# Causal attention in two Macaron layers: in the odd steps a rounding and two subtractions change their places

**Trace summary.** One profiled execution on the slowest core, in us unless ns is written; L12 is line 12 of the kernel. 1 busy time (PEld: TensorE's weight loads), 2 busy tenths in 40 slices (PEclk: granted clock), 3 DMA queues, 4 the chain that ended last, 5 costly groups with the idle time before them and its releaser, 6 DMA issues.

```text
span 2084.9 us, 35833 instructions
## 1 busy us (share of the span) xinstructions
PE 2070.2 (99%) x14719; PEld 1920.2 (92%) x14719; DVE 1655.4 (79%) x2476; ACT 985.0 (47%) x1491; POOL 149.8 (7%) x120
## 2 busy tenths in 40 slices
PE   9999999999999999999999999999999999999998
PEld 7999998889888889999989999988898888999998
DVE  7998887658754789898799988766696458898886
ACT  6444444446533545444454444443564345454443
POOL 0000003100120300000110000030002102000002
PEclk9999999999999999999999999999999999999999
DMA  6333323422231343333243333143233214333321
GB/s 198 102 112 93 112 87 102 136 81 97 95 111 43 91 127 112 109 110 92 72 122 112 112 107 112 55 153 102 67 117 101 81 61 132 102 112 92 112 87 57
DMA packets 268031, 212.35 MB, mean 102 GB/s; under 512 B 7422, under 2 KB 234332, under 8 KB 267868
## 3 DMA queue, kind: packets, MB, share of 16 engines
q1 hardware_dynamic: 264608, 205.55, 31.6%
q10 hardware_dynamic: 3260, 4.51, 0.8%
HBM read 207.93 MB, written 2.10 MB: 101 GB/s over the span
## 4 chain that ended last, share of the span: by engine, by line
PE 93%; DVE 5%; ACT 1%; issue 1%; DMA 0%; SPq 0%; POOL 0%; POOLq 0%; DVEq 0%; ACTq 0%
PE ps L2175 18%; PE ps L2048 13%; PE ps L2050 13%; PE ps L2049 13%; PE ps L2356 11%; PE ps L2358 11%; PE ps L2357 11%; DVE nb L1904 1%; DVE w_lo L1231 1%; ACT ex L1120 1%; DVE ex L1924 1%; DMA raw<-in_ffn_wgu_dram 0%; DVE ps L1902 0%; PE ps L2510 0%; PE ps L2701 0%
## 5 line engine op out<-in xcount | busy, mean ns | idle before, releaser
L2175 PE MATMUL ps<-hid_hi,wn_hi 128*128 128x256 f32 x1088 | 211.9, 276 | 0.0
L2175 PE MATMUL ps<-hid_lo,wn_hi 128*128 128x256 f32 x1088 | 211.8, 276 | 0.0
L2175 PE MATMUL ps<-hid_hi,wn_lo 128*128 128x256 f32 x1088 | 211.8, 276 | 0.0
L1490 DVE SCALAR_TENSOR_TENSOR h<-ps,h 128x512 f32<-128x512 f32 x224 | 153.0, 685 | 30.2 <-PE ps L2175 26.7
L692 ACT ACTIVATE w_hi<-raw 128x2048 fp32r<-128x2048 f32 x61 | 117.0, 1918 | 123.0 <-PE ps L2050 90.8
L2175 PEld LDWEIGHTS ps<-hid_lo,wn_hi 128*128 128x128 f32 x1088 | 163.9, 188 | 0.0
L2175 PEld LDWEIGHTS ps<-hid_hi,wn_hi 128*128 128x128 f32 x1088 | 163.7, 188 | 0.0
L2175 PEld LDWEIGHTS ps<-hid_hi,wn_lo 128*128 128x128 f32 x1088 | 163.7, 188 | 0.0
L2356 PE MATMUL ps<-hn_hi,form_hi 128*128 128x256 f32 x576 | 159.0, 276 | 0.0
L2358 PE MATMUL ps<-hn_hi,form_lo 128*128 128x256 f32 x576 | 159.0, 276 | 0.0
L2357 PE MATMUL ps<-hn_lo,form_hi 128*128 128x256 f32 x576 | 159.0, 276 | 0.0
(11 more groups left out here) (356 smaller groups left out, 6167.7 us busy)
## 6 DMA issues: line engine op xcount, KB each, us to landing
sraw<-in_ffn_wgu_dram SPq DMA_DIRECT2D x144, 512.0 KB, 4.9
raw<-in_ffn_wd_dram SPq DMA_DIRECT2D x48, 512.0 KB, 3.8
raw<-in_ffn_wd_dram SPq DMA_DIRECT2D x80, 256.0 KB, 4.0
raw<-in_w_in_dram SPq DMA_DIRECT2D x40, 512.0 KB, 4.4
raw<-in_cross_wkv_dram SPq DMA_DIRECT2D x32, 512.0 KB, 4.3
raw<-in_ffn_wgu_dram SPq DMA_DIRECT2D x30, 512.0 KB, 4.8
raw<-in_w_out_dram SPq DMA_DIRECT2D x16, 512.0 KB, 3.9
raw<-in_cross_wq_dram SPq DMA_DIRECT2D x16, 512.0 KB, 3.9
```

Of the source, the lines that this page charges most:

```text
L1490: dve.scalar_tensor_tensor(out=h[:, m, :], in0=ps[:, down_bank(c, m), :], scalar=0.5, in1=h[:, m, :], op0=ALU.mult, op1=ALU.add).then_inc( ...
L2175: last = pe.matmul(ps[:, bank, c], w, src[:, b, c], start=opens, stop=stop and n == 2, skip_group_check=half == 1)
```

**Starting point.**

| what | value |
|---|---|
| time, median of 3 runs | 2085.18 us (2084.51 to 2085.24) |
| the profiled execution's own time | 2086.68 us |
| its span, first to last instruction | 2084.9 us |
| busy shares of the span | PE 99%, PEld 92%, DVE 79%, ACT 47%, POOL 7% |
| chain that ended last, by engine | PE 93%, DVE 5%, ACT 1%, issue 1% |
| TensorE's granted clock over the span | 0.998 |

**Task.**

```python
def one_block(args):                       # 128 queries of every head, against keys up to their own
    qblk, start = args
    causal = key_pos[None, :] <= q_pos[:, None]
    s1 = jnp.einsum('bhqd,bhkd->bhqk', qblk[:, :, 0], k1).astype(jnp.float32)
    s2 = jnp.einsum('bhqd,bhkd->bhqk', qblk[:, :, 1], k2).astype(jnp.float32)
    p1 = jax.nn.softmax(jnp.where(causal, s1, NEG_INF), axis=-1)
    p2 = jax.nn.softmax(jnp.where(causal, s2, NEG_INF), axis=-1)
    w = (p1 - lam32 * p2).astype(vh.dtype)
    return jnp.einsum('bhqk,bhkd->bhqd', w, vh)
...
kv = (mem_n @ wkv).reshape(b, m, 2, N_CROSS_HEADS, CROSS_HEAD_DIM)   # cross attention's keys and values
```

**Patch.** At odd steps ScalarE runs `kv_high` ahead of the step's two exponentials instead of behind them. At odd steps VectorE runs `kv_low` ahead of `split_half` instead of behind it. At steps 3, 7, 11 and 15 VectorE runs `turned_low` ahead of `maxima` instead of behind. No instruction is added, removed or resized, and no wait is.

```diff
@@ ScalarE
                 for s in range(22):
+                    if s % 2 and s < 16:
+                        kv_high(s)
                     if s < 16:
                         exponentials(s)
                     if s == 0:
                         round_gm(3)
-                    if s % 2 and s < 16:
-                        kv_high(s)
                     if 1 <= s < 17:
                         turned_high(s)
@@ VectorE
+                    if s < 16 and s % 4 == 3:
+                        turned_low(s - 1)
                     if s < 16:
                         maxima(s)
                     if s == 0:
                         gate_chunk(3)
-                    if 2 <= s < 17 and s % 4 != 1:
+                    if 2 <= s < 17 and s % 2 == 0:
                         turned_low(s - 1)
+                    if s % 2 and s < 16:
+                        kv_low(s)
                     if 1 <= s <= 17:
                         split_half(L, CK + s // 2 + 1, s % 2)
-                    if s % 2 and s < 16:
-                        kv_low(s)
                     if s < 16:
                         attn_weights(s)
```

**Forecast.** TensorE was taken to bound the kernel (93% of the chain, 78.03 of 80 us in the loop). Losses 3.36 less gains 0.39 make 2.97 us a layer, 5.9 in both: 2091.1 us, range 2087.5 to 2093.2.

**Outcome.** New time over old: 1.0034, so close to no change.

The changed kernel took 2091.97 us, the median of 7 runs (2090.98 to 2093.56), against 2085.18 us before, in 7 runs made beside them (2084.17 to 2085.39). The ratio is 1.0034, with a 95% interval of 1.0025 to 1.0044: slower by more than the 0.2% that a measurement of this kernel tells from no change. The forecast was 2091.1. The profiled execution took 2092.94, with a span of 2091.2.

What follows compares the result with a forecast made beforehand.

Steps and rivals of the forecast that it cites:

- The sum: Both attention loops: losses 3.36 less gains 0.39, 2.97 us a layer slower, 5.9 us in two layers.
- The chain from E: From E, modelled end of an odd step's last matmul, through `kv_high`, `kv_low`, split to TensorE's next group: 2.53 us.
- The losses by step: TensorE's next group starts later after steps 1, 3, 7, 11 and 15: 3.36 us a layer together.
- The gains: Transposes at steps 4 and 16 wait less for VectorE: 0.21 + 0.18 = 0.39 us a layer, bounds 0 and about 0.6.
- the first road: Odd steps: `kv_high`, `kv_low`, split, then TensorE's next group, E + 2.53 us; the only road counted.
- both roads: Odd steps: `kv_low` and split, or exponentials and next scores; about equally long, the second adding at most 0.9 us a layer.
- The wait for `kv_high`: VectorE's wait grows at steps 1, 3, 7, 11, 15, above a microsecond at 1 and 15; gone at 9, 13.
- the cover: Steps 5, 9, 13: TensorE's other work before the next group hides the delay, 0.90 us to spare at step 9; no loss.
- Rival 1: VectorE paces the loop; its 7.9 us idle at odd steps vanish: faster, 2077.3 us at the cap; chance 0.08.
- Rival 2: No measurable change: step 1's delay is absorbed, only step 15 counts, 2087.2 us; or short chain, 2089.3; chance 0.15.
- Rival 3: Odd steps: both roads end after one another, 7.7 us slower, 2092.9 us; chance 0.77 together with the forecast.

Runs made afterwards that it cites:

- the first experiment: Changed kernel with VectorE's split back ahead of `kv_low` at odd steps, the rest of the change kept: 2087.95 us, ratio 1.0014 to the kernel before.
- the fourth experiment: Kernel before with `kv_high` between the two exponentials at odd steps, VectorE's order untouched: 2082.95 us, ratio 0.9989.
- the two single steps: Kernel before with the change at step 15 only: 2089.42 us; with `kv_high` and `kv_low` moved at step 1 only: 2086.96 us.
- step 15 alone: Kernel before with all three moves of the change made at step 15 only: 2089.42 us, ratio 1.002.

**Why the prediction was right, and where its steps were not.**

**The sum held, in sign and size.** Forecast 2.97 us a layer; measured 2.97 in the layer in which the clock stayed. Two such layers make 5.9, and the two fastest executions (2090.98 and 2090.99, mean clock 0.999) lie 5.8 above the median before, and 6.8 above the fastest before. The other five lie 0.9 to 2.6 higher, at 0.998. That the fall of the clock is in those too is likely but was seen in one trace only.

**The chain from E.** Shown link by link above: 2.54 against 2.53.

**The losses by step.** Forecast and measured in the first layer: step 1 1.08 and 1.09, step 3 0.35 and 0.40, step 7 0.44 and 0.48, step 11 0.10 and 0.13, step 15 1.39 and 1.41. The sum of the unrounded differences is 3.50 instead of 3.36.

**The gains.** Step 4 gave 0.23 for 0.21. Step 16 gave only 0.08 for 0.18, in the second layer (gap 0.66 before, 0.58 after). This term was mis-sized: the 0.11 of a transpose that waits for nothing was read behind a matmul of 128x256, which start 0.12 apart; at step 16 they are of 128x512 and start 0.23 apart, and after the change the transposes came just that long behind the last of them, 1583.32 to 1583.55. There was no more to win. Steps 9 and 13, which the text did not list, gave 0.09 and 0.12. Together 0.52 for 0.39. With the losses that makes 2.98, against 2.97 by the layer's length. The text had the losses too low by 0.14 and the gains by 0.13; that the two cancel is luck.

**Which road ends last.** "I count only the first and let the other add at most 0.3" was the wrong way round at four of five steps. At 1, 3, 7 and 11 TensorE's waits name the exponentials, and taking the first road away there changed 0.05 us or less. The number came out because both roads are equally long: at step 7 the scores start at 509.10, that is E + 2.03, where the forecast had the exponentials done at E + 1.97; 0.55 of scores behind that is E + 2.58. Only at step 15, where no scores are left, is the first road the whole cause. Whoever had undone the split to win back the 5.9 us on the strength of that text would have won back 2 x 1.54, as the first experiment shows (89.84 - 88.30); by the medians it is 4.0, in which the fall of the clock is likely a part.

**The wait for `kv_high`** grew at steps 1, 7, 11 and 15 and is gone at 9 and 13, as said. At step 3 it did not grow, against the text, but fell from 0.54 to 0.37, while TensorE's gap there grew by 0.40: VectorE came to `kv_low` later, and the chain from E did not change by that. So the length of VectorE's wait is no measure of what a step costs. The wait also stands at step 5, 1.07 us, which the text did not name; it costs nothing, for the gap there is 3.63 before and after. That is the cover counted for steps 5, 9 and 13.

**Rival 1, VectorE as the pace,** falls by the fourth experiment: there its wait for `kv_high` went from 7.9 to 0.5 us, and the time fell by 2.2, about 0.3 us for each microsecond. In the first experiment the same wait is 0.5 us too, and the time is 2.8 above the kernel before. The Trainium skill, Perfetto Trace Analysis, section Identifying the Most-Contended Engine, would have the engine with the highest occupancy optimized first; by that section's measure VectorE came first, with 72.71 us against 71.57 of weight loads. Its relief brought a small gain in the one experiment and none in the other: TensorE's matmuls filled 78.03 of the same 80 us. **Rival 2** falls by the two single steps: step 1 counts by itself and isn't absorbed. **Rival 3** is not what happened: the roads ran side by side.

**What was missing** is the clock. The forecast treated a wait as worth its length; the wait at step 15 was also followed by half clock that cost 1.61 us, in one layer of two. That it came of the wait is not shown.

**What to carry to other kernels.**

On an engine that works in order, place an instruction at the point where its input becomes ready: find by the rows when the producer ends, and put it behind as much other work as fits before that; both extremes, too late (before) and too early (the change, and the first experiment with the split back ahead), lost time to a place in the middle. When a wait is moved, count every road that meets behind it and see which ends last, since undoing the wrong one gives nothing back. When two engines are locked in step, measure the gap of the busiest by starts at each step, for its losses add up while the partner's idle time mostly does not.

**What was unexpected of the hardware.**

The granted clock fell to 0.50 after TensorE had resumed from a wait of 1.78 us, and during full work: from 547.55 on the matmuls of 128x512 start 0.23 apart, from 548.82 on 0.43. It cost 1.61 us. The same wait of 1.78 us in the second layer of the same execution left the clock at 1.00, and so did that of the kernel with step 15 alone, in both layers. So the length of the wait alone does not decide it; what does was not found. The kernel before, whose gap there is 1.41, kept 1.00 in the loops of both layers (the earlier trace rows for the first).

But the fall is not peculiar to the changed kernel. In the profiled execution of the kernel before it stands far ahead of the loops, where TensorE had resumed at 13.93 us from a wait of 1.87 us for `w_hi`. The window (columns as above):

```profile
15.00:18.00 3.00, 3.00 (x8) 2.32 (x7) 2.96 (x6) 3.00 (x7) 0.00 (x0) 0.50 1.04 305
```

In the changed kernel's profiled execution the clock is 1.00 there, behind a wait of 1.6 us for the same. Its first cross K/V matmul comes at 472.42, in the kernel before at 473.71, though nothing ahead of it was changed. This is why the two layers' 4.53 + 2.97 = 7.50 us show as only 6.26 between the two profiled executions (2092.94 and 2086.68): 1.29 of them were lost ahead of the loop, before, and the clock there is a likely reason, in part at least.
